# Splitting an expert's weight low parts eight to four between the vector engine and GpSimd

## The edit

GpSimd makes the low parts of chunks 2, 5, 8 and 11 in place of 2, 6 and 10. The counts that are waited for follow. GpSimd gets one wait ahead of its loop, for the first expert's chunk 2, which VectorE makes ahead of its own loop.

```diff
-    e_lo_p = sem("expert_lo_chunks_2_6_10")
+    e_lo_p = sem("expert_lo_chunks_2_5_8_11")
...
     def by_pool(j):
 
-        return j % 4 == 2
+        return j % 3 == 2
 
     def wait_lo(eng, e, j):
 
         if by_pool(j):
-            eng.wait_ge(e_lo_p, 3 * e + j // 4 + 1)
+            eng.wait_ge(e_lo_p, 4 * e + j // 3 + 1)
         else:
-            eng.wait_ge(e_lo_d, 9 * e + j - (j + 2) // 4 + 1)
+            eng.wait_ge(e_lo_d, 8 * e + j - (j + 1) // 3 + 1)
...
                                          bass.IndirectOffsetOnAxis(ap=ig_cur[1][:], axis=0)).then_inc(gathered[1], 16)
+            pool.wait_ge(e_lo_p, 1)
             run_experts(pool, body)
             scatter(NEXP - 1)
```

## What the kernel has to compute

```python
def expert_choice_ffn(h, w_router, w_gate, w_up, w_down):
    ...
    cap = max(1, EC_CAPACITY * n_tok // N_EXPERTS)
    gate, idx = lax.top_k(aff.T, cap)
    xe = jnp.take(t, idx, axis=0)
    hid = jax.nn.silu(jnp.einsum("ecd,edf->ecf", xe, w_gate)) * jnp.einsum("ecd,edf->ecf", xe, w_up)
    ye = jnp.einsum("ecf,efd->ecd", hid, w_down) * gate[..., None].astype(h.dtype)
    out = jnp.zeros_like(t).at[idx.reshape(-1)].add(ye.reshape(-1, D))
    return out.reshape(B, S, D)
```

## Where the time went without the edit

| | before |
|---|---|
| median of 3 runs | 2328.2 us (2325.05 to 2329.71) |
| profiled execution | 2326.03 us, span 2324.3 us |
| mean granted TensorE clock | 0.988 |
| busy, whole span | PE 96%, VectorE 47%, ScalarE 39%, GpSimd 21% |
| chain of waits, largest parts | PE L2565 23%, PE L2575 7% |
| low parts on VectorE (L2404) | 143, mean 2671 ns, 378.0 us |
| low parts on GpSimd (L2302) | 47, mean 4872 ns, 229.0 us |

### One profiled run, no edit

How to read it: one execution, slowest core, us unless ns; L and a number is a source line. 1 busy time by engine, 2 the same in 40 slices (tenths; PEclk the granted TensorE clock), 3 DMA queues, 4 the chain that set the end, 5 groups by cost and what they waited for, 6 DMA issues and landing times. The chain is left out here.

```text
span 2324.3 us, 33553 instructions
## 1 busy us (share of the span) xinstructions
PE 2232.8 (96%) x13633; PEld 1771.0 (76%) x13633; DVE 1086.9 (47%) x1494; ACT 907.1 (39%) x1416; POOL 489.7 (21%) x296
## 2 busy tenths in 40 slices
PE   7999999999999999999999999969999999999998
PEld 5877666666788888888887878857777777777775
DVE  5444445444532332000115553586566656665663
ACT  6433343434510001211112123335556565656563
POOL 0011110110300000000000001423544454455443
PEclk9999999999999999999999999979999999999999
DMA  6300000001011111222326556546887888788875
GB/s 198 110 28 20 28 28 19 19 19 55 1 46 36 36 37 58 82 82 81 93 77 194 174 192 208 179 163 251 310 303 287 300 312 302 283 302 317 297 281 168
DMA packets 192901, 347.35 MB, mean 149 GB/s; under 512 B 12928, under 2 KB 124288, under 8 KB 192256
## 3 DMA queue, kind: packets, MB, share of 16 engines
q1 hardware_dynamic: 181792, 314.02, 38.8%
q0 software_dynamic: 10368, 31.46, 4.8%
q10 hardware_dynamic: 608, 0.00, 0.0%
HBM read 302.46 MB, written 42.99 MB: 149 GB/s over the span
## 5 line engine op out<-in xcount | busy, mean ns | idle before, releaser
L2404 DVE TENSOR_TENSOR elo<-eraw,ehi 128x2048 fp32r<-128x2048 f32 x143 | 378.0, 2671 | 223.2 <-ACT ehi L2327 223.1
L2327 ACT ACTIVATE ehi<-eraw 128x2048 fp32r<-128x2048 f32 x189 | 359.2, 1923 | 184.6 <-DMA eraw<-in_w_eu 132.3
L2302 POOL TENSOR_TENSOR elo<-eraw,ehi 128x2048 fp32r<-128x2048 f32 x47 | 229.0, 4872 | 368.8 <-ACT ehi L2327 368.8
L2565 PE MATMUL bank_pair<-ehi,tokens_hi_lo 128*128 128x512 f32 x1024 | 284.2, 394 | 1.5 <-issue 1.5
L2565 PEld LDWEIGHTS bank_pair<-ehi,tokens_hi_lo 128*128 128x128 f32 x1024 | 190.4, 189 | 52.9 <-issue 14.6
L1400 PE MATMUL bank_pair<-hT_hi,whi 128*128 128x512 f32 (+1 forms) x576 | 204.0, 354 | 1.2 <-PEq L1190 1.2
L1401 PE MATMUL bank_pair<-hT_lo,whi 128*128 128x512 f32 (+1 forms) x576 | 204.0, 354 | 0.0
L1402 PE MATMUL bank_pair<-hT_hi,wlo 128*128 128x512 f32 (+1 forms) x576 | 203.7, 354 | 0.0
L981 PE MATMUL bank_pair<-hT_hi,whi 128*128 128x512 f32 (+1 forms) x528 | 201.8, 382 | 0.0
L982 PE MATMUL bank_pair<-hT_lo,whi 128*128 128x512 f32 (+1 forms) x528 | 188.4, 357 | 0.0
L983 PE MATMUL bank_pair<-hT_hi,wlo 128*128 128x512 f32 (+1 forms) x528 | 188.3, 357 | 0.0
(11 more groups left out here) (302 smaller groups left out, 4099.4 us busy)
## 6 DMA issues: line engine op xcount, KB each, us to landing
eraw<-in_w_eg SPq DMA_DIRECT2D x64, 1024.0 KB, 8.1
eraw<-in_w_eu SPq DMA_DIRECT2D x64, 1024.0 KB, 10.7
eraw<-in_w_ed SPq DMA_DIRECT2D x64, 1024.0 KB, 8.5
raw<-in_w_in SPq DMA_DIRECT2D x64, 512.0 KB, 4.1
scratch_g<-sig SPq DMA_DIRECT2D x24, 640.0 KB, 3.4
sig<-scratch_g SPq DMA_DIRECT2D x24, 512.0 KB, 3.5
wbr<-in_w_bc SPq DMA_DIRECT2D x16, 384.0 KB, 4.4
xt<-in_x SPq DMA_DIRECT2D x10, 512.0 KB, 4.7
```

What stands on the lines that cost most here:

```text
L2302: nc.gpsimd.tensor_tensor(elo[jn % NES][:], eraw[raw_slot(i, jn)][:], ehi[jn % NES][:].bitcast(F32), ALU.subtract).then_inc(e_lo_p, 1)
L2327: nc.scalar.activation(ehi[j % NES][:], eraw[raw_slot(i, j)][:], ACT.Copy).then_inc(e_hi, 1)
L2404: nc.vector.tensor_tensor(elo[j % NES][:], eraw[raw_slot(i, j)][:], ehi[j % NES][:].bitcast(F32), ALU.subtract).then_inc(e_lo_d, 1)
L2565: ins = nc.tensor.matmul(sums[:, a, :], t, w[:, kk, 512 * a:512 * a + 512], start=(k == 0 and n == 0), stop=(k == KD - 1 and n == 2))
```

## Expected

The prediction took TensorE to set the pace in the expert stage. Late hidden rows, 4 x 1.2 + 12 x 0.3 = 8.4 us, added to 2328.2 us gave about 2337 us, range 2326 to 2349.

## Measured

About level: a run takes 0.4% more time than it did.

| | before | after |
|---|---|---|
| median | 2327.9 us (2325.05 to 2329.71, 7 runs) | 2338.2 us (2332.26 to 2339.28, 7 runs) |
| ratio | | 1.004, 95% interval 1.003 to 1.0049 |
| profiled execution: span | 2324.3 us | 2336.5 us |
| first gate product of expert 0 to the end of the span | 756.6 us | 764.9 us |
| VectorE's low parts | 143, 378.0 us | 127, 464.4 us |

The change makes the kernel 10.3 us slower. In the two profiled executions the expert stage is 8.3 us longer; the other 3.9 us of the spans' difference lie ahead of it, in code that the change doesn't touch and where the granted clock differed (0.98 and 0.97 between 200 and 600 us before, 0.96 and 0.96 after).

What follows compares the result with a forecast made beforehand.

Steps and rivals of the forecast that it cites:

- TensorE sets the pace, so VectorE's relief gains nothing: Expert stage: TensorE is busy for all 120.00 us of a stretch, VectorE for 71.50; taking VectorE work away gains nothing by itself.
- The two engines hardly work side by side: Low-part subtractions: a VectorE one meeting GpSimd's took 4.31 us, ending about one undisturbed duration (2.3 us alone) after GpSimd.
- Chunk 8 on GpSimd, then 9 and 10, then the hidden rows, 1.2 us late in the expert shown: Ahead of the hidden rows: GpSimd ends about 1735.6, VectorE's 10 at 1740.2; first half at 1740.8, wanted at 1739.64.
- four experts at 1.2 us, twelve at 0.3 us: Loss at the hidden rows over sixteen experts, smaller in the twelve where VectorE waited 1.0 us for TensorE; sum 8.4 us.
- Chunk 8 usually arrives a microsecond earlier than in the expert shown, and nothing is lost: Strongest counter-case: VectorE's queue clears before TensorE asks for the hidden rows, giving 2328 us; chance of the same time 0.36.

## Looking back

### Why the forecast of 2337 us was right, and where a term was off

**The main cause.** An expert's weights come as twelve chunks, 0 to 11, and each needs a low part, the weight less its rounded copy. The change puts the low part of chunk 10 on VectorE's queue in front of the hidden rows, which TensorE turns between the up and the down products. In the kernel before, VectorE itself waited about a microsecond for the up products ahead of the hidden rows in twelve of sixteen experts, and TensorE never waited to turn them. After the change TensorE begins to turn them 0 to 1.4 us late, counted from the end of its up phase (the up products with their prompt part): 8.5 us over the sixteen experts, while the rest of the stage takes as long as before to within 0.3 us. With the same split, and only the hidden rows made ahead of chunk 10's low part, the kernel took 2328.2 us against 2327.4 us before: the loss was gone.

**"TensorE sets the pace, so VectorE's relief gains nothing": right.** Four chunks on GpSimd at other places (2, 6, 10, 11) took VectorE as many subtractions off and came to a ratio of 1.0 (0.999 to 1.0009).

**"The two engines hardly work side by side": right, and one part of the loss.** In the change VectorE's chunk 9 took 4.75 us in the expert looked at, where 2.29 us is its undisturbed time, since GpSimd was at work on chunk 8 for the first 2.6 us of it. The Trainium skill ("SBUF — State Buffer", section "Who interferes with whom") says that a VectorE instruction with two SBUF inputs contends with a GpSimd instruction that reads SBUF, that the port pair they share is an exclusive lock, and that the order of issue decides which of them waits. The trace agrees: 1741.70, when GpSimd ended, and 2.16 us more make up VectorE's end at 1743.86. With GpSimd's chunk 8 cut to 0.47 us (its low part left out for most columns) the lateness fell from 8.5 to 4.9 us and the kernel took 2332.9 us against 2327.4 us.

**"Chunk 8 on GpSimd, then 9 and 10, then the hidden rows, 1.2 us late in the expert shown": right in its order, somewhat large.** That expert was 0.86 us late.

**The mis-sized term: four experts at 1.2 us, twelve at 0.3 us.** The forecast added 1.2 us for each of the four experts in which VectorE didn't wait ahead of the hidden rows before the change, and 0.3 us for each of the other twelve. That came out at 8.4 us, and 8.5 us was measured, but so near a sum is luck: both parts were off and made up for each other. The four are experts 0, 3, 8 and 13; expert 3, with its hidden rows at 1736.49, is the one looked at. In the kernel before, the hidden rows of the other three also followed chunk 9's low part with no wait for TensorE:

```profile
1598.40 1.28 DVE L2419 TENSOR_TENSOR hidden_rows_s<-bank_pair,hidden_rows_s 128x512 f32<-128x512 f32 x2
...
1969.05 1.29 DVE L2419 TENSOR_TENSOR hidden_rows_s<-bank_pair,hidden_rows_s 128x512 f32<-128x512 f32 x2
...
2201.77 1.28 DVE L2419 TENSOR_TENSOR hidden_rows_s<-bank_pair,hidden_rows_s 128x512 f32<-128x512 f32 x2
```

After the change these four are late by 0.82, 0.86, 0.93 and 0.73 us, 3.3 us in place of 4.8. The other twelve lose 5.2 us in place of 3.6: 0.43 us on average, but anything from 0 to 1.40 us. What the sum took as given was that weights land as before. They didn't: chunk 10's high part, which its low part needs, ended on average 3.2 us ahead of the end of the up phase in place of 4.1 us, and in five experts, all among the twelve and with 3.0 of their 5.2 us, VectorE began chunk 10's low part only when that had ended.

**"Chunk 8 usually arrives a microsecond earlier than in the expert shown, and nothing is lost": the arrival nearly right, the end wrong.** Chunk 8's high part ended on average 9.4 us ahead of the end of the up phase, before and after the change, where the expert shown had 8.7 us. These 0.7 us were not enough.

**The place in the queue is not enough by itself.** With chunk 10 in front of the hidden rows but GpSimd making only 2 and 6, so that 9 isn't held up, and with chunk 10's high part ending 4.3 us ahead of the end of the up phase on average, the kernel took 2328.6 us against 2327.7 us, 0.4 us late in all. A held-up chunk 9 or late weights for chunk 10 turn the place into a loss: in the change the late weights set the time in the five experts with 3.0 us, and the held-up chunk 9 in the others with 5.5 us.

**Not the number of GpSimd's chunks.** Three chunks at 2, 5 and 8, as many as in the kernel before, took 2337.9 us against 2327.4 us.

**What stays open.** Why chunk 10's weights land later is argued only. GpSimd issues the gather of the next expert's tokens about 2.2 us earlier in the change (13.5 against 11.3 us ahead of the end of the up phase), and the scatter 4.4 us later (25.9 against 30.3 us), as its rows on ScalarE wait for index copies that come late on VectorE (81.5 us in all); both are transfers that run while weights come in, 303 GB/s together in the stretch shown. The kernels that had both shifts saw chunk 10's high part end 3.0 to 3.3 us ahead of the end of the up phase on average, those with neither 4.1 and 4.3 us, the one with the gather's shift alone 3.6 us, each in one profiled execution; no run moved the scatter alone. The 10.3 us between the medians and the 8.3 us of the stage agree within the interval (7.0 to 11.4 us); about the rest the traces show only that the part ahead of the experts varies between executions (the stage began at 1567.7 to 1572.2 us in kernels that have the same instructions there).

### What to carry to other kernels

When work is moved from one helper engine to another, list what each engine then does in order ahead of each result that the limiting engine waits for; the number of instructions moved said nothing here, what stood ahead of the hidden rows and when it could start decided. If two engines hold each other up, also look at which of their instructions now meet just ahead of such a result. The cheapest repair is often the order on the engine that was relieved: do what is awaited first, then the work with slack, which here cost only a few moved lines.

### What the runs showed of the hardware

VectorE's and GpSimd's subtractions hold each other up in both directions, and an instruction with an operand in PSUM was spared. GpSimd's timeline in one expert of the kernel before, the one whose hidden rows start at 1736.49 us:

```profile
1735.70 5.29 POOL L2302 TENSOR_TENSOR elo<-eraw,ehi 128x2048 fp32r<-128x2048 f32 x1 [0.51 <-ACT ehi L2327]
```

GpSimd's subtraction starts while VectorE is still at chunk 9 (until about 1736.5) and takes 5.29 us in place of 4.6 us: here GpSimd is the one that waits. VectorE's hidden rows, which read one operand from PSUM, start at 1736.49 in the middle of it, and the two halves take 1.28 us together, no longer than the 1.27 us that they take after the change, when GpSimd is idle. The Trainium skill ("SBUF — State Buffer", section "Who interferes with whom") says that a VectorE instruction with at most one SBUF input, outside its two-port modes, doesn't contend with GpSimd; this trace agrees.

Fewer subtractions on VectorE can so mean more busy time on it: 143 took 378.0 us before, 127 took 464.4 us after, and 398.6 us where GpSimd had its four at 2, 6, 10 and 11.
